# Latent columns and rotary query rows placed among the last gates, value rows among the first up-projections

### What is the reference?

```python
z = x @ w_in
xs, gs, cq, ckv, kr, gm = split(z)            # widths 512, 512, 256, 128, 64, 512
ys = s5_branch(xs, ...) * silu(gs)            # s5 ends in: y = gelu(y); y * sigmoid(y @ w_glu + b_glu)
ym = mla_branch(cq, ckv, kr, cos, sin, ...) * silu(gm)
mix = concatenate([ys, ym]) @ w_out

def mla_branch(...):                          # 4 heads, 1024 positions
    q = rms_norm(cq, g) @ w_uq                # per head: 128 plain, 64 rotary
    q = [q_plain, rotary(q_rot, cos, sin)]
    k_plain, v = rms_norm(ckv, g) @ w_ukv     # per head: 128 and 128
    k = [k_plain, rotary(kr, cos, sin)]       # rotary part shared by the heads
    softmax(q k^T * scale, causal) @ v
```

### Which lines change?

The latents' columns are made in two halves after the fourth and the fifth gate of the loop, and the keys' remainders right behind. The eight rotary query rows are made, from the same products and operations, in groups of two, three and three after the last three pairs of gate and projection (the last group behind the last projection). They are kept in `ROPE_ROWS`, a place where three rows of the output weight were loaded at the block's start; that load of three rows is issued later. In the attention block a value row follows each of the first head's six up-projections and two more stand behind them, in other PSUM banks.

```diff
+ROPE_ROWS = X2R + 5 * D
@@ project_second, TensorE
+        def latent_columns(half):
+            pe.wait_ge(rows_ready, 1)
+            for n in range(4 * half, 4 * half + 4):
+                c, h = n // 2, n % 2
+                if n >= 4:
+                    pe.wait_ge(l_taken, n - 3)
+                for i in range(4):
+                    src = lat[:, 4 * h + i, c * P:(c + 1) * P] if c < 3 else kr2[:, 4 * h + i, :]
+                    last = nc.tensor.transpose(PS[:, n % 4, i * P:(i + 1) * P], src, ident)
+                last.then_inc(l_tr, 1)
+
+        def rotary_rows(i):
+            if i == 0:
+                pe.wait_ge(K.up_in, 48)
+                pe.wait_ge(l_taken, 8)
+                pe.wait_ge(key_rest, 2)
+            if i >= 4:
+                pe.wait_ge(r_ready, i - 3)
+            for c in range(2):
+                last = nc.tensor.matmul(PS[:, i % 4, 0:256], cqT[:, c, i * P:(i + 1) * P], wuq[:, c, :, 128:192], start=(c == 0), stop=(c == 1))
+            last.then_inc(r_mm, 1)
...
             project(8 + n)
-        pe.wait_ge(rows_ready, 1)
-        for n in range(8):
...
-            last.then_inc(l_tr, 1)
+            if n in (3, 4):
+                latent_columns(n - 3)
+            if n >= 5:
+                for i in ((0, 1), (2, 3, 4), (5, 6, 7))[n - 5]:
+                    rotary_rows(i)
@@ project_second, ScalarE: the takes of the transposes, after take_projection(8 + n)
+            if n in (3, 4):
+                for m in range(4 * n - 12, 4 * n - 8):
+                    take_latent_columns(m)
@@ project_second, VectorE: in the loop, behind each gate's product
+            if n == 4:
+                for h in range(2):
+                    dve.wait_ge(l_taken, 7 + h)
+                    rows = kr_parts[64:128, h * 512:(h + 1) * 512]
+                    nc.vector.tensor_tensor(rows, PS[64:128, 2 + h, :], rows.bitcast(fp32), ALU.subtract).then_inc(key_rest, 1)
+            if n >= 5:
+                for i in ((0, 1), (2, 3, 4), (5, 6, 7))[n - 5]:
+                    take_rotary_rows(i)
@@ latent_attention
+    V_BANKS = (0, 1, 2, 3, 6, 7, 2, 3)
...
-            sp.dma_start(K.at(X2R + 4 * D, 3, D), w_out[:, 4:7, :]).then_inc(wout_in, 16)
+            sp.dma_start(K.at(X2R + 4 * D, D), w_out[:, 4, :]).then_inc(wout_in, 16)
...
-            sp.wait_ge(t_done, up_job[MLA_HEADS - 1, 3] + 1)
-            sp.dma_start(K.at(X2R + 7 * D, D), w_out[:, 7, :]).then_inc(wout_in, 16)
+            sp.wait_ge(t_done, up_job[MLA_HEADS - 1, UPS - 1] + 1)
+            sp.dma_start(K.at(X2R + 5 * D, 3, D), w_out[:, 5:8, :]).then_inc(wout_in, 16)
...
                 if u == 0:
                     pe.wait_ge(rest_clear, 2)
+                    pe.wait_ge(v_ready, 2)
+                if u == 1:
+                    pe.wait_ge(v_ready, NT)
...
-            pe.wait_ge(r_ready, NT)
-            pe.wait_ge(v_ready, NT)
+            pe.wait_ge(K.up_in, 48)
             for g in range(UPS):
                 project_up(g)
+                value_rows(g)
+            value_rows(6)
+            value_rows(7)
```

More of the change, by code:

```diff
@@ L2214, in project_second @@
     yg, ygT, ysT, gmT = K.at(YG, TC, CH), K.at(YMT, 4, S), K.at(YST, 4, S), K.at(GMT, 4, S)
+    wuq, rope_rows = K.at(W_UQ, 2, 4, 192), [K.at(ROPE_ROWS + D * n, NT, 2, 64) for n in range(2)]
+    q1, q2 = K.at(YG + 2048, 4, 32), K.at(YG + 2304, 4, 32)
     sg = K.at(YG, 2, 512)
@@ L2235, in project_second @@
     rows_ready, l_tr, l_taken, sig_used = s("rows"), s("l_tr"), s("l_taken"), s("sig_used")
+    key_rest, r_mm, r_ready = s("key_rest"), s("r_mm"), s("r_ready")
     x_hi, x_rest, w_hi, w_rest = s("x_hi"), s("x_rest"), s("w_hi"), s("w_rest")
@@ L2330, in take_projection, with take_latent_columns @@
             nc.scalar.activation(dst, PS[:, 4 + h, :], ACT.Silu).then_inc(proj_ready, 1)
+        def take_latent_columns(n):
+            c, h = n // 2, n % 2
+            act.wait_ge(l_tr, n + 1)
+            dst = (cqT[:, c, :] if c < 2 else ckvT if c == 2 else kr_parts)[:, h * 512:(h + 1) * 512]
+            scale = cols2[:, 36 + c:37 + c] if c < 3 else 1.0
+            nc.scalar.activation(dst, PS[:, n % 4, :], ACT.Copy, scale=scale).then_inc(l_taken, 1)
         take_projection(0)
@@ L2376, in tt, with take_rotary_rows @@
             link(nc.vector.tensor_tensor(out, a, b, op), signal)
+        def take_rotary_rows(i):
+            dve.wait_ge(r_mm, i + 1)
+            x = PS[:, i % 4, 0:256].rearrange("p (h e) -> p h e", h=4)
+            c, sn = (a[:, i, :].unsqueeze(1).to_broadcast([P, 4, 32]) for a in (cos, sin))
+            for out, a, b, op in ((0, c, sn, ALU.subtract), (32, sn, c, ALU.add)):
+                tt(q1, x[:, :, 0:32], a, ALU.mult)
+                tt(q2, x[:, :, 32:64], b, ALU.mult)
+                for pair in range(2):
+                    ins = nc.vector.tensor_tensor(rope_rows[pair][:, i, :, out:out + 32], q1[:, 2 * pair:2 * pair + 2, :], q2[:, 2 * pair:2 * pair + 2, :], op)
+                    if out and pair:
+                        ins.then_inc(r_ready, 1)
+                    else:
+                        chain.by(ins)
+                dve.wait_ge(order, chain.n)
+            dve.wait_ge(r_ready, i + 1)
         args = Count(arg_ready)
@@ L2428, in latent_attention @@
     cqT, ckvT, kr_parts, ymT, gmT = K.at(CQT, 2, S), K.at(CKVT, S), K.kr_parts, K.at(YMT, 4, S), K.at(GMT, 4, S)
-    cos, sin = K.at(ROPE, NT, 32), K.at(ROPE + 256, NT, 32)
     o = ROPE + 512
@@ L2442, in latent_attention @@
     causal, sb, pt = K.at(YGT, S), K.at(YGT + S, 2, S), K.at(SECW + 4 * S, 2, S)
-    rope_rows = [K.at(YGT + 3 * S, NT, 2, 64), K.at(SECW + 6 * S, NT, 2, 64)]
-    t1, t2 = K.at(SECW + 4 * S, 4, 32), K.at(SECW + 4 * S + P, 4, 32)
+    rope_rows = [K.at(ROPE_ROWS + D * n, NT, 2, 64) for n in range(2)]
     assert SECW + 7 * S <= W_UQ and W_UQ + 1536 <= ARENA
@@ L2487, in latent_attention @@
         causal_in, order, rest_clear, mix_hi = s("causal_in"), s("order"), s("rest_clear"), s("mix_hi")
-        v_mm, v_ready, r_mm, r_ready, up_hi = s("v_mm"), s("v"), s("r_mm"), s("r"), s("up_hi")
+        v_mm, v_ready, up_hi = s("v_mm"), s("v"), s("up_hi")
         s_done, s_taken, nm_ready, exp_done, t_done, t_taken, pv_done, o_ready, rl_ready = (s(n) for n in ("s", "s_taken", "nm", "exp", "t", "t_taken", "pv", "o", "rl"))
@@ L2514, in _, with value_rows @@
         def _(pe):
[L2515 to L2523, removed]
+            def value_rows(i):
+                if i >= 6:
                     pe.wait_ge(v_ready, i - 3)
-                nc.tensor.matmul(PS[:, i % 4, :], ckvT[:, i * P:(i + 1) * P], wuv, start=True, stop=True).then_inc(v_mm, 1)
+                nc.tensor.matmul(PS[:, V_BANKS[i], :], ckvT[:, i * P:(i + 1) * P], wuv, start=True, stop=True).then_inc(v_mm, 1)
             def scores(u):
@@ L2604, in _, with take_value_rows @@
         def _(act):
-            for i in range(NT):
+            def take_value_rows(i):
                 act.wait_ge(v_mm, i + 1)
-                nc.scalar.copy(vr[:, i, :], PS[:, i % 4, :]).then_inc(v_ready, 1)
+                nc.scalar.copy(vr[:, i, :], PS[:, V_BANKS[i], :]).then_inc(v_ready, 1)
             def round_up(g):
@@ L2615, in _ @@
                 round_up(g)
+                take_value_rows(g)
+            take_value_rows(6)
+            take_value_rows(7)
             for step in range(len(units) + 2):
@@ L2648, in link @@
                 dve.wait_ge(signal.sem, signal.n)
[L2650 to L2664, removed]
             def rest_of_up(g):
```

### What did one profiled run look like?

The page is one execution under the profiler, slowest core; times in us unless marked ns, Lnnn a source line. Parts: engine busy times, 40 slices in busy tenths (PEclk is TensorE's granted clock), DMA queues, the critical chain, the costliest instruction groups (busy, mean ns, idle before and its releaser), DMA issues. The chain is left out here.

```text
span 2138.4 us, 23688 instructions
## 1 busy us (share of the span) xinstructions
PE 2045.8 (96%) x9647; PEld 1536.8 (72%) x9647; DVE 1070.8 (50%) x1773; ACT 642.7 (30%) x1058; POOL 263.9 (12%) x134
## 2 busy tenths in 40 slices
PE   4898999999999999999999999999999989999997
PEld 2554557588777777777777888677857756889875
DVE  6789979780122322422321323799873334541445
ACT  4632122122233333332333421112224433340332
POOL 1010112012211111111111222000001200040000
PEclk9999999999999999999999999999999999999999
DMA  9211132213111111111112121522011210030100
GB/s 346 74 60 50 58 100 79 59 30 118 40 30 41 30 51 30 40 40 40 30 41 89 50 59 33 207 76 94 11 23 50 64 69 11 11 144 15 63 36 40
DMA packets 128278, 135.40 MB, mean 63 GB/s; under 512 B 14732, under 2 KB 107479, under 8 KB 127131
## 3 DMA queue, kind: packets, MB, share of 16 engines
q1 hardware_dynamic: 122877, 111.71, 16.5%
q0 software_dynamic: 5152, 22.15, 2.8%
q10 hardware_dynamic: 142, 0.03, 0.0%
HBM read 116.90 MB, written 15.80 MB: 62 GB/s over the span
## 5 line engine op out<-in xcount | busy, mean ns | idle before, releaser
L175 PE MATMUL banks<-h_hi,fr_w_rest 128*128 128x512 f32 x1152 | 466.0, 404 | 11.5 <-DVE h_rest L970 6.4
L176 PE MATMUL banks<-h_rest,fr_w_hi 128*128 128x512 f32 x1152 | 451.5, 392 | 0.0
L177 PE MATMUL banks<-h_hi,fr_w_hi 128*128 128x512 f32 x1152 | 451.1, 392 | 0.0
L175 PEld LDWEIGHTS banks<-h_hi,fr_w_rest 128*128 128x128 f32 x1152 | 217.4, 189 | 81.6 <-issue 35.4
L177 PEld LDWEIGHTS banks<-h_hi,fr_w_hi 128*128 128x128 f32 x1152 | 217.3, 189 | 47.4
L176 PEld LDWEIGHTS banks<-h_rest,fr_w_hi 128*128 128x128 f32 x1152 | 217.6, 189 | 42.7 <-issue 1.2
L1575 DVE COPY arena<-banks 128x768 f32<-128x768 f32 (+1 forms) x64 | 52.8, 825 | 368.4 <-PE banks L1336 368.4
L1256 POOL TENSOR_TENSOR fr_w_rest<-arena,fr_w_hi 128x1024 fp32r<-128x1024 f32 x45 | 107.5, 2389 | 523.7 <-ACT fr_w_hi L1419 523.7
L1442 ACT ACTIVATE arena<-banks,arena 128x512 f32<-128x512 f32 x92 | 63.2, 687 | 262.3 <-PE banks L177 262.2
L824 DVE SCALAR_TENSOR_TENSOR arena<-arena 128x1024 f32<-128x1024 f32 (+4 forms) x120 | 135.1, 1126 | 4.1
L512 PE MATMUL banks<-arena 128*128 128x512 f32 x256 | 117.2, 609 | 8.5 <-issue 4.4
(11 more groups left out here) (365 smaller groups left out, 3418.7 us busy)
## 6 DMA issues: line engine op xcount, KB each, us to landing
arena<-in_w_in SPq DMA_DIRECT2D x80, 512.0 KB, 3.9
arena<-in_w_ada POOLq DMA_DIRECT2D x6, 2048.0 KB, 18.1
arena<-in_w_out SPq DMA_DIRECT2D x10, 512.0 KB, 7.3
arena<-in_x SPq DMA_DIRECT2D x4, 1024.0 KB, 8.7
arena<-in_fwd SPq DMA_DIRECT2D x16, 256.0 KB, 2.9
filter_spectra<-arena POOLq DMA_DIRECT2D x2, 2048.0 KB, 7.6
arena<-in_inv SPq DMA_DIRECT2D x16, 256.0 KB, 2.6
arena<-filter_spectra SPq DMA_DIRECT2D x2, 2048.0 KB, 8.9
```

Source lines behind the costliest of these rows:

```text
L175: nc.tensor.matmul(out, ll, rh, start=start, stop=False)
L176: nc.tensor.matmul(out, lh, rl, start=False, stop=False)
L177: return nc.tensor.matmul(out, lh, rh, start=False, stop=stop)
```

### How long did it take before?

| | us |
|---|---|
| median of 3 runs (2138.18 to 2143.98) | 2141.23 |
| profiled execution, its own time | 2140.15 |
| its span in the trace | 2138.4 |
| TensorE busy (PE) | 2045.8 (96%) |
| VectorE busy (DVE) | 1070.8 (50%) |
| ScalarE busy (ACT) | 642.7 (30%) |
| mean granted TensorE clock | 0.991 of full |

### What happened to the run time?

About level: a run takes 0.16% less time than it did.

| | before | after |
|---|---|---|
| median of 15 runs each, us | 2140.98 | 2136.90 |
| lowest and highest, us | 2138.05, 2144.75 | 2134.42, 2140.67 |
| span of the profiled execution, us | 2138.4 | 2134.1 |
| TensorE busy, us | 2045.8 | 2044.0 |
| VectorE busy, us | 1070.8 | 1071.6 |

The ratio is 0.9984, with a 95% interval of 0.9976 to 0.9991: 3.4 us less, between 1.9 and 5.1. It is clear of noise, and small.

A forecast was written before the change was run, and what follows sets the result against it. TensorE was taken to bound the loop's last stretch, not the tail behind it. Terms 8.2 + 7.4 + 1.4 + 14.5 + 1.8 = 33.3 us against 36.4, 3.1 less, gave 2138.1 us, range 2134.2 to 2141.8.

The forecast's parts named there:

- transposes and five rotary rows in the loop: Saturated end of the projection loop: transposes (3.8 us) and five rotary rows (4.4 us) lengthen it by 8.2 us.
- tail behind the last projection, three rotary rows on VectorE: Behind the last projection: 0.9 us plus three rotary rows at about 2.17 us each on VectorE, 7.4 us.
- block boundary: From the end of the key rows to the attention block's first product: stays at 1.4 us.
- up-projections and value rows together: Start of the attention block: 7.5 us of up-projection work plus value rows (7.0) filling its waits, 14.5 us.
- lower clock, now on the path: Attention block: granted clock of 0.92 over 22 us loses 1.8 us, formerly hidden by VectorE's chain.
- the same part before, from the first transpose to the first scores: Part the change can touch, in the old kernel: from 1737.5 to the first scores at 1773.88, 36.4 us.
- the earlier waits of the up-projections: First head's up-projections before the change: waits ahead of the last one, estimated at 1.4 us like the last.
- VectorE and ScalarE have room in the loop: Projection loop: both engines have room for the moved work, so no waits were expected; no separate size given.
- The tail stays: Behind the last projection: the last three rotary rows still stand there, a tail of 7.4 us.
- The clock's loss was hidden and now falls on the path: Attention block: the 1.8 us lost to the lower clock, hidden before by VectorE's chain, now falls on the path.
- The forecast's way to slower: TensorE idles longer at the boundary; clock stays low through all 14.5 us, losing 12.7 more, ending near 2151 us.

### Why was the prediction right?

The forecast was 2138.1 us, 3.1 us under the 2141.2 before, within 0.3%; it measured 2136.9 against 2140.98, a ratio of 0.9984 (0.9976 to 0.9991).

**The main cause.** The gain is 3.3 us in the stretch that the change touches (76.20 to 72.90 us from VectorE's product of the fourth gate, the last thing ahead of the change, to the first scores). No work was removed, TensorE's least of all. What went is time that TensorE spent waiting for VectorE, or working at its pace: for 18.25 us the eight rotary rows on VectorE had set the pace, and then the first head's up-projections stood in three waits of 2.27 us together (0.49, 0.38 and 1.40) for their roundings and remainders. Five of the eight rotary rows now pass under saturated products, and the value rows, which were free before under VectorE's chain, fill the waits of the up-projections. TensorE was idle for 8.31 us of the stretch before and is for 6.17 now, all of it ahead of the attention block; its busy time fell from 67.89 to 66.73 us, as the rotary products, busy for 9.37 us when they ran partly at the lower clock, take 7.39 in the loop. Neither half does it alone. With only the value rows interleaved the kernel became slower, by a ratio of 1.0033 (7.15 us in the stretch); with everything but the interleaving the stretch was 76.22 us, as before.

**The terms, as forecast and as measured.**

| term, us | forecast | measured |
|---|---|---|
| transposes and five rotary rows in the loop | 8.2 | 7.9 |
| tail behind the last projection, three rotary rows on VectorE | 7.4 | 7.4 |
| block boundary | 1.4 | 1.5 |
| up-projections and value rows together | 14.5 | 14.1 |
| lower clock, now on the path | 1.8 | 1.9 |
| sum | 33.3 | 32.9 |
| the same part before, from the first transpose to the first scores | 36.4 | 36.2 |

The transposes were the term sized most off by share (3.8 forecast, 3.5 measured: after each half of them the next gate's product comes 10.64 us behind the one before, not 8.88, which is 2 x 1.76). The first three terms come from the timeline after: the rotary rows' last group starts 47.90 us behind the gate's product, where the transposes had started at 40.02; VectorE ends 7.4 us later, at 1750.31; the block starts at 1751.82. The last two are the 16.07 us from there to the scores, split by two runs. With the last three rotary rows moved ahead of the last projection, and with five useless products that kept TensorE busy in the tail, the same work took 14.14 us at the full clock, so the clock's share is 1.93.

Two of the forecast's readings were off by a little, and their errors partly cancel. It began the old part at 1737.5 us, but the first product of the transposes starts at 1737.70, so the part was 36.2 us long and not 36.4. And it put the earlier waits of the up-projections at 1.4 us as an estimate, which left 7.5 us of work: in the trace they are 1.1 (0.22, 0.49 and 0.38), which would leave 7.8 and make the term 14.8. Interleaved, the products took 14.14.

**VectorE and ScalarE have room in the loop,** so that the moved work makes TensorE wait nowhere there. Right: TensorE was busy 22.80 of the last 22.80 us of the loop.

**The tail stays:** the last three rotary rows still wait for VectorE behind the last projection. Right, and it was the largest piece left. With those three rows ahead of the last projection the kernel took 2132.3 us, a ratio to before of 0.9958 (0.9944 to 0.9972), and in the trace 5.67 us less than the whole change: 3.74 of the tail and 1.93 of the clock.

**The clock's loss was hidden and now falls on the path.** Right: 1.8 us forecast, 1.93 measured. The granted clock stood at its lower level, 1.2 GHz (0.50 of full in the trace), over the first 3.8 us of the block, after TensorE had stood idle for 6.17 us. With the last three rotary rows ahead of the last projection, and with the five useless products, TensorE was idle for 2.48 and 1.86 us there, and the clock stood at 2.4 GHz (1.00). The Trainium skill names these two levels in "TensorE: Matmul & The Clock Gate", "What's actually happening"; the trace agrees, with 0.50 and 1.00. That the size fits is in part luck. The forecast took over the loss of before, where TensorE had been idle for 3.80 us and the clock fell only once it worked again; after the change it was idle for 6.17 and the clock fell during that time. With all value rows first the same 6.17 us were followed by a loss of 2.5 us and not 1.93. The forecast's way to slower, the lower clock through all of the block, did not come. When TensorE waited 7.47 us for VectorE inside the block (value rows interleaved, nothing else changed), it lost 3.1 us.

**What the forecast left out** is the step behind the first scores. ScalarE now reaches the exponential's table (1.28 us) behind the last value copies, and 0.3 us of the gain go there. It does not change the outcome.

**The medians differ by 4.1 us and the stretch by 3.3, less 0.3.** Both the 4.1 and 3.0 lie in the interval of the ratio (1.9 to 5.1 us). The two profiled spans differ by 4.3, but they are no measure of the change: 2.7 of it lies ahead of the change, most of it where the clock fell once in the execution of before, and after's lost 1.7 to the clock at the last block boundary, where before's did not. That dip came in three of the seven profiled executions of this study. The code is the same there and the idle time too (1.73 to 1.74 us), but all three are among the four kernels that load two rows of the output weight later (the whole change and its variants), and none of the other three had it; so chance is likely and not shown.

### What carries over to other kernels?

Work that runs in the shadow of another engine's chain is free where it stands; moving it pays only together with the move that takes the chain away, so such halves must be costed together. Measure a small change from the last event ahead of it to the first behind it, since spans of single executions differ by more than this gain elsewhere. At a block's end, look at what follows the last saturated product: moving the vector work of three row tiles ahead of it was worth more (5.67 us in the trace) than the whole change had been (3.30), because TensorE's idle time was paid for twice, as itself and as a lower clock behind it.

### What did the runs show of the hardware?

A lower clock costs time or not according to what stands on the path. Idle for 3.80 us ahead of the attention block (before), TensorE had about 3.5 us at half the clock (0.92 over 22 us), but under VectorE's chain, where it cost nothing: VectorE's rows began 2.15 us apart, as they did with only the latents' columns moved, where the clock was 1.00 over these first rows. Idle for 6.17 us it lost 1.93 us on the path, and 2.5 with the value rows first (9.54 us busy for what takes 7.03). Idle for 7.47 us within a block it lost 3.1.

The clock need not fall while TensorE is idle. Before, it was at its full level in the block's first microsecond, and fell when TensorE was at work again; after the change it fell within the idle time. The windows of before (the first three) and of after:

```profile
1745.20:1746.20 1.00, 0.89 (x4) 0.84 (x5) 0.00 (x0) 0.00 (x0) 0.93 (x2) 1.00 0.00 0
1746.20:1747.20 1.00, 1.00 (x4) 0.80 (x4) 0.68 (x3) 0.00 (x0) 0.90 (x2) 0.55 1.04 164
1747.20:1748.20 1.00, 1.00 (x4) 0.82 (x3) 0.90 (x5) 0.00 (x0) 0.00 (x0) 0.50 0.91 356
```

```profile
1747.00:1748.00 1.00, 0.00 (x0) 0.00 (x0) 0.90 (x5) 0.00 (x0) 0.00 (x0) 1.00 0.00 0
1748.00:1749.00 1.00, 0.00 (x0) 0.00 (x0) 0.84 (x5) 0.00 (x0) 0.00 (x0) 0.95 0.00 0
1749.00:1750.00 1.00, 0.00 (x0) 0.00 (x0) 0.90 (x5) 0.00 (x0) 0.00 (x0) 0.50 0.00 0
```

The clock also fell where there was little idle time right ahead. With only the latents' columns moved into the loop, TensorE had waited for 0.86, 1.02 and 1.02 us ahead of the last three rotary rows, and the clock fell there (0.57 over 4 us) and cost 1.70. At the last block boundary, with 1.73 us idle, it fell in three executions of seven (0.72 over 6 us in the one after the change). In the other four the clock did not fall there, after the same idle time. What decides it stays open.

Of where a vector engine's work stands under matmuls, the Trainium skill says in "TensorE: Matmul & The Clock Gate", "Loop structure matters more than you think", that a copy of the result out of PSUM by VectorE does not break PE warmth, where the next products follow immediately. In the loop, where they did, the trace agrees, with a clock of 1.00 while VectorE took rotary rows out of PSUM. At the block's end, where they did not and TensorE was idle for 6.17 us, the clock was 0.50 behind VectorE's rows.
